# Eighteen fixed places for expert weights, a shorter routing, first projection before the norm, and the last two expert sets interleaved

### What does this kernel compute?

```python
def rms_norm(x, w, eps=RMS_EPS):
    xf = x.astype(jnp.float32)
    y = xf * lax.rsqrt(jnp.mean(xf * xf, axis=-1, keepdims=True) + eps)
    return (y * w.astype(jnp.float32)).astype(x.dtype)

# trunk
hn = rms_norm(h, norm1_w[l])
proj = hn @ w_in[l]                       # (256, 1024) @ (1024, 2816)
...                                       # four mixers, per-group norm
h = h + mixed @ w_out[l]
h = h + hier_moe(rms_norm(h, norm2_w[l]), ...)
...                                       # final rms_norm

def hier_moe(h, coarse_w, coarse_b, fine_w, fine_b, w_gate, w_up, w_down):
    """Two-level routing: top-1 expert group, then top-2 SwiGLU experts within it."""
    B, T, D = h.shape
    xt = h.reshape(B * T, D)
    coarse = (xt @ coarse_w + coarse_b).astype(jnp.float32)
    p_coarse = jax.nn.softmax(coarse, axis=-1)
    gsel = jnp.argmax(coarse, axis=-1)
    g_onehot = jax.nn.one_hot(gsel, MOE_GROUPS, dtype=jnp.float32)
    p_g = jnp.sum(p_coarse * g_onehot, axis=-1, keepdims=True)
    fine = (jnp.einsum('nd,gde->nge', xt, fine_w) + fine_b).astype(jnp.float32)
    fine_sel = jnp.einsum('ng,nge->ne', g_onehot, fine)
    top_v, top_i = lax.top_k(fine_sel, MOE_TOPK)
    w_top = p_g * jax.nn.softmax(top_v, axis=-1)
    expert_ids = gsel[:, None] * MOE_PER_GROUP + top_i
    combine = jnp.einsum('nk,nke->ne', w_top,
                         jax.nn.one_hot(expert_ids, N_EXPERTS, dtype=jnp.float32)).astype(xt.dtype)
    y = jnp.zeros_like(xt)
    for e in range(N_EXPERTS):
        he = jax.nn.silu(xt @ w_gate[e]) * (xt @ w_up[e])
        y = y + combine[:, e:e + 1] * (he @ w_down[e])
    return y.reshape(B, T, D)
```

### Which lines change?

- **Places.** Every unit number u = 0 to 5 of a set has a fixed place, so eighteen pieces have room in place of twelve and three more that were used once. The work tiles move into the same tensor, and units 4 and 5 lie partly over them. Unit 5 of the first set is loaded piece by piece: after the output projection, after the copies of the second norm's result, and after the router's products. A later unit waits for the use of the same unit one set earlier.
- **First projection.** Group 0 is multiplied from x times the gain, without the row scale; VectorE applies the scale to the product. The product for the mean square is issued between the two halves of group 0. One square moves from VectorE to ScalarE, and parts of VectorE's table work move behind the token shifts.
- **Routing.** Fewer VectorE instructions stand between the counts and the first one-hot matrix; the fourth slot of a set without an overfull expert is handled otherwise. The gathered tokens are copied out in two halves, each as soon as its products are done, and each gate unit waits only for its half.
- **End.** Gate and up of the last set are computed before the down products of the set before it. The last down weights come by halves of the output columns (rows of 512 values, where they were whole rows of the piece), the second half in two parts, and the last scatter, the residual sums and the squares go by the same halves.

Memory: the places of the weights and what else lives there:

```diff
+EARLY = 4 * NB * (SEQ + 1) + 4 * NB * SEQ
+FAR = 4104
...
-        spread = sb("spread", [P, 8192 + 4 * NB * (SEQ + 1) + 4 * NB * SEQ])
-        work = sb("work", [P, 18, 512])
+        spread = sb("spread", [P, 8192 + EARLY + 18 * 512])
+        work = spread[:, 8192 + EARLY:].rearrange("p (n t) -> p n t", t=512)
...
+        x_plain = ring[:, 22528:24576].rearrange("p (c t) -> p c t", c=DC)
...
-        PWT = spread[:, 4096:4352]
-        junk = spread[:, 4352:5376]
-        def piece(n, x):
-            if n == LATE:
-                a = (5632, 8192, 10240)[x]
-                return spread[:, a:a + PIECE]
-            a = home(n) * UNIT + x * PIECE
-            return ring[:, a:a + PIECE]
+        PWT = lxp[:, :, :].rearrange("p b t -> p (b t)")[:, 0:256]
+        junk = w(0, 2)
+        hT_end = w(8).rearrange("p (c s) -> p c s", c=FC)
+        PWT_end = w(9)[:, 0:256]
+        LAST = SETS - 1
+        def unit_home(n):
+            u = n % 6
+            return (ring, u * UNIT) if u < RING else (spread, FAR + (u - RING) * UNIT)
         def piece_cols(n, x, a, b):
-            return piece(n, x)[:, a:b]
+            t, o = unit_home(n)
+            return t[:, o + x * PIECE + a:o + x * PIECE + b]
         def chosen_cols(n, steps, a, b):
-            if n == LATE:
-                return spread[:, bass.ds(steps + (5632 + a), b - a)]
-            return ring[:, bass.ds(steps + (home(n) * UNIT + a), b - a)]
+            t, o = unit_home(n)
+            return t[:, bass.ds(steps + (o + a), b - a)]
```

The weight loads (SyncE queue):

```diff
+            def load_piece(n, x):
+                t, u = n // 6, n % 6
+                src = (wg_d, wg_d, wu_d, wu_d, wd_d, wd_d)[u]
+                sp.dma_start(piece_cols(n, x, 0, PIECE), src[expert(members(t)[x]), :, (u % 2) * PIECE:(u % 2 + 1) * PIECE]).then_inc(unit_full[u], 16)
             def load_unit(n):
-                t, u = n // 6, n % 6
-                for x, k in enumerate(members(t)):
-                    src = (wg_d, wg_d, wu_d, wu_d, wd_d, wd_d)[u]
-                    sp.dma_start(piece(n, x), src[expert(k), :, (u % 2) * PIECE:(u % 2 + 1) * PIECE]).then_inc(
-                        late_full if n == LATE else unit_full[home(n)], 16)
-            for n in range(LATE - 1):
+                for x in range(len(members(n // 6))):
+                    load_piece(n, x)
+            for n in range(RING - 1):
                 sp.wait_ge(proj_mm, 3 * n + 3)
                 load_unit(n)
...
             sp.wait_ge(s5_y, 4)
             sp.dma_start(wo, w_out.rearrange("(c p) n -> p c n", p=P)).then_inc(s_wout, 16)
-            load_unit(LATE - 1)
+            load_unit(RING - 1)
             sp.wait_ge(mg_sq, 3)
             sp.dma_start(hN, x.rearrange("(b p) d -> p b d", p=P)).then_inc(s_xnat, 16)
...
             sp.dma_start(fw, final_w.partition_broadcast(P)).then_inc(s_rows, 16)
             sp.wait_ge(wo_mm, 4)
-            load_unit(LATE)
-            for n in range(LATE + 1, UNITS):
-                sp.wait_ge(unit_used[occupant(n) % 6], occupant(n) // 6 + 1)
+            load_unit(RING)
+            load_piece(RING + 1, 0)
+            sp.wait_ge(x2c_kept, 2)
+            load_piece(RING + 1, 1)
+            sp.wait_ge(logit_mm, 2)
+            load_piece(RING + 1, 2)
+            for n in (*range(6, 6 * LAST - 2), *range(6 * LAST, 6 * LAST + 4), 6 * LAST - 2, 6 * LAST - 1):
+                sp.wait_ge(unit_used[n % 6], n // 6)
                 load_unit(n)
-            sp.wait_ge(routed, 1)
+            for half in range(2):
+                n = 6 * LAST + 4 + half
+                sp.wait_ge(unit_used[n % 6], LAST)
+                for c, arrives in (((0, 4), unit_full[4]),) if half == 0 else (((0, 2), unit_full[5]), ((2, 4), end_full)):
+                    for j, k in enumerate(members(LAST)):
+                        sp.dma_start(piece_cols(n, j, c[0] * 512, c[1] * 512).rearrange("p (c d) -> p c d", d=512),
+                                     wd_rows[expert(k), :, c[0]:c[1], half * 512:(half + 1) * 512]).then_inc(arrives, 16)
+            sp.wait_ge(routed, 2)
```

TensorE, front:

```diff
-            pe.wait_ge(sq_dve, 1)
-            i = mm(ps[2][:, 0:SEQ], ones[:, :], w(0)[:, 0:SEQ], start=True, stop=True)
-            i.then_inc(ms_mm, 1)
...
-                    if g == 0 and b == 0:
-                        pe.wait_ge(xn_ready, c + 1)
+                    if g <= 1 and b == 0:
+                        pe.wait_ge(xn_ready, DC * g + c + 1)
                     i = mm(ps[g % 2][:, b * SEQ:(b + 1) * SEQ], win(g)[:, c, b * P:(b + 1) * P],
-                           xT_t[:, c, :], start=c == 0, stop=c == DC - 1)
+                           (x_plain if g == 0 else xT_t)[:, c, :], start=c == 0, stop=c == DC - 1)
...
+                if g == 0:
+                    pe.wait_ge(sq_dve, 1)
+                    mm(ps[2][:, 0:SEQ], ones[:, :], w(0)[:, 0:SEQ], start=True, stop=True).then_inc(ms_mm, 1)
```

TensorE, experts:

```diff
-                i.then_inc(gath_mm, 1)
-            def scatter(last=False):
+                    if c % 4 == 3:
+                        i.then_inc(gath_mm, 1)
...
+            def scatter_end(n):
+                for tb in range(TB):
+                    mm(ps[2 * tb + n], PWT_end[:, tb * P:(tb + 1) * P], Yb[:, n * 512:(n + 1) * 512],
+                       start=False, stop=False, skip_group_check=True).then_inc(y_mm, 1)
...
-                    pe.wait_ge(*((late_full, 48) if n == LATE else (unit_full[home(n)], arrived(n))))
+                    pe.wait_ge(unit_full[u], arrived(n))
+                    if u < 2:
+                        pe.wait_ge(xg_kept, t * 2 + u + 1)
...
+            def experts(t):
+                steps = pe.value_load(step_i[:, t:t + 1], min_val=0, max_val=2 * PIECE)
+                gates(t, steps)
+                if t:
+                    scatter_set(t - 1)
+                else:
+                    pe.wait_ge(routed, 2)
+                products(uB, t, 2, steps)
+                pe.wait_ge(p_ready, t + 2)
+                gather()
+                hidden(t)
+                if t == LAST - 1:
+                    gates(LAST, None)
+                    pe.wait_ge(pwt_k, LAST + 1)
+                    products(uB, LAST, 2, None)
+                    hidden(LAST)
                 pe.wait_ge(ht_k, t + 2)
-                if t < SETS - 1:
-                    pe.wait_ge(xg_kept, t * 2 + 4)
-                products((d0, d1), t, 4, steps, late)
+                pe.wait_ge(xg_kept, t * 2 + 4)
+                products((d0, d1), t, 4, steps)
             pe.wait_ge(routed, 1)
-            for t in range(SETS):
+            for t in range(LAST):
                 experts(t)
-            pe.wait_ge(y_k, 2 * SETS + 2)
-            pe.wait_ge(pwt_k, SETS + 1)
-            scatter(last=True)
+            scatter_set(LAST - 1)
+            pe.wait_ge(ht_k, LAST + 2)
+            for half in range(2):
+                n = 6 * LAST + 4 + half
+                pe.wait_ge(unit_full[4 + half], arrived(n))
+                for c in range(FC):
+                    if half and c == 2:
+                        pe.wait_ge(end_full, 32)
+                    for k in range(2):
+                        rows = slice(2 * TILE * k, 2 * TILE * k + 2 * TILE)
+                        m_ = mm((d0, d1)[half][rows, :], hT_end[:, c, rows], piece_cols(n, k, c * 512, (c + 1) * 512), start=c == 0, stop=c == FC - 1)
+                m_.then_inc(unit_used[4 + half], 1)
+                if half:
+                    pe.wait_ge(pwt_k, LAST + 2)
+                    for q in range(2):
+                        pe.wait_ge(y_k, 2 * LAST + 3 + q)
+                        scatter_end(q)
```

ScalarE:

```diff
+            def keep_xg(t):
                 for q in range(2):
+                    act.wait_ge(gath_mm, t * 2 + q + 1)
                     A.copy(xg[:, 4 * q:4 * q + 4, :].rearrange("p c s -> p (c s)"), ps[6 + q]).then_inc(xg_kept, 1)
...
+            with act.Fori(0, LAST - 1) as t:
+                silu(t)
+                keep_xg(t + 1)
+                keep_y(t)
+            silu(LAST - 1)
+            keep_xg(LAST)
+            act.wait_ge(h_k, LAST)
+            silu(LAST)
+            keep_y(LAST - 1)
+            act.wait_ge(unit_used[4], SETS)
+            A.copy(Yb[:, 0:512], ps[6]).then_inc(y_k, 1)
+            act.wait_ge(unit_used[5], SETS)
+            A.copy(Yb[:, 512:1024], ps[7]).then_inc(y_k, 1)
...
-                row_rstd(tb, True)
+                act.wait_ge(ysum, tb + 1)
+                row_half(tb, 0)
+                row_first(tb)
+            for tb in range(TB):
+                act.wait_ge(ysum, tb + 3)
+                row_half(tb, 1)
+                row_rstd(tb)
```

VectorE, front:

```diff
-            dve.wait_ge(s_x, 16)
-            link(tt(w(2, 2), xs[:, 1024:2048], xs[:, 1024:2048], MUL))
-            dve.wait_ge(sq_act, 1)
+            dve.wait_ge(s_par, 16)
+            dve.wait_ge(s_x0, 16)
+            for c in range(DC):
+                if c == DC // 2:
+                    dve.wait_ge(s_x, 16)
```

(111 more changed lines are left out.)

84 lines of the change are left out of this document (24 added, 60 removed).

### What did one profiled run look like?

The page is one execution under the profiler, slowest core; times in us unless marked ns, Lnnn a source line. Parts: engine busy times, 40 slices in busy tenths (PEclk is TensorE's granted clock), DMA queues, the critical chain, the costliest instruction groups (busy, mean ns, idle before and its releaser), DMA issues.

```text
span 728.6 us, 10012 instructions
## 1 busy us (share of the span) xinstructions
PE 572.1 (79%) x4286; PEld 289.0 (40%) x4286; DVE 224.8 (31%) x431; ACT 106.9 (15%) x189; POOL 22.8 (3%) x59
## 2 busy tenths in 40 slices
PE   0999999767788799788767777677976778768885
PEld 0888887445443554232312323123231232313231
DVE  7985479956962711010100101001010010101013
ACT  2123331116301401010000100001000010000103
POOL 2260000000000000000000000000000000000000
PEclk9999999897789889998989999899898998989998
DMA  8942140037102339999999999999999999999991
GB/s 340 390 174 96 81 163 19 23 111 295 59 1 77 164 138 423 422 421 419 422 422 418 422 424 419 421 423 419 421 422 421 420 423 420 421 421 420 421 379 65
DMA packets 32315, 223.29 MB, mean 306 GB/s; under 512 B 3600, under 2 KB 3728, under 8 KB 6288
## 3 DMA queue, kind: packets, MB, share of 16 engines
q1 hardware_dynamic: 32272, 222.65, 74.3%
HBM read 221.59 MB, written 1.05 MB: 306 GB/s over the span
## 4 chain that ended last, share of the span: by engine, by line
DMA 47%; PE 38%; DVE 10%; ACT 2%; SPq 2%; issue 1%; DVEq 0%; ACTq 0%
DMA ring<-in_w_up 16%; DMA ring<-in_w_gate 16%; DMA ring<-in_w_down 14%; PE banks L625 11%; PE banks L986 11%; PE banks L839 4%; PE banks L990 2%; PE banks L956 1%; PE banks L743 1%; SPq L450 1%; DMA xs<-in_xT 1%; DVE spread L1500 1%; PE banks L821 1%; PE banks L963 1%; PE banks L934 1%
## 5 line engine op out<-in xcount | busy, mean ns | idle before, releaser
L986 PE MATMUL banks<-ring,spread 128*32 (+1 forms) x1888 | 249.1, 676 | 97.6 <-DMA ring<-in_w_gate 45.2
L986 PEld LDWEIGHTS banks<-ring,spread 128*32 128x32 f32 x1888 | 64.3, 122 | 274.4 <-issue 244.7
L625 PE MATMUL banks<-xs,ring 128*128 128x256 f32 x352 | 81.7, 391 | 5.5 <-DVE xs L1359 5.5
L1772 DVE TENSOR_TENSOR spread<-kept_hq,work 128x256 f32<-128x256 f32 x23 | 9.7, 421 | 234.9 <-PE banks L986 212.0
L625 PEld LDWEIGHTS banks<-xs,ring 128*128 128x128 f32 x352 | 68.2, 196 | 18.4 <-issue 8.8
L1808 DVE TENSOR_TENSOR spread<-banks,spread 128x512 f32<-128x512 f32 x11 | 11.6, 1058 | 148.9 <-PE banks L986 139.3
L963 PE MATMUL banks<-spread 128*128 128x512 f32 x88 | 40.7, 605 | 1.2 <-ACT spread L1267 1.2
L1255 ACT COPY spread<-banks 128x512 f32<-128x512 f32 x22 | 11.8, 589 | 192.6 <-PE banks L956 192.6
L956 PE MATMUL banks<-spread,sml 128*128 128x128 f32 x176 | 36.9, 293 | 3.5 <-DVE spread L1772 3.5
L956 PE MATMUL banks<-spread,work 128*128 128x128 f32 x176 | 35.7, 286 | 0.0
L956 PEld LDWEIGHTS banks<-spread,sml 128*128 128x128 f32 x176 | 28.4, 203 | 12.2 <-issue 8.6
(11 more groups left out here) (406 smaller groups left out, 493.0 us busy)
## 6 DMA issues: line engine op xcount, KB each, us to landing
ring<-in_w_gate SPq DMA_DIRECT2D x64, 1024.0 KB, 20.9
ring<-in_w_up SPq DMA_DIRECT2D x64, 1024.0 KB, 20.3
ring<-in_w_down SPq DMA_DIRECT2D x61, 1024.0 KB, 20.9
ring<-in_w_in SPq DMA_DIRECT2D x11, 1024.0 KB, 18.3
spread<-in_w_out SPq DMA_DIRECT2D x1, 4096.0 KB, 14.4
spread<-in_w_down SPq DMA_DIRECT2D x3, 1024.0 KB, 7.1
xs<-in_xT SPq DMA_DIRECT2D x2, 512.0 KB, 4.7
xs<-in_x SPq DMA_DIRECT2D x1, 1024.0 KB, 6.0
```

The costliest lines, as they stand in the source:

```text
L625: i = mm(ps[g % 2][:, b * SEQ:(b + 1) * SEQ], win(g)[:, c, b * P:(b + 1) * P], xT_t[:, c, :], start=c == 0, stop=c == DC - 1)
L986: m_ = mm(out_bank[rows, :], lhs[:, c, rows], wt, start=c == 0, stop=c == last, tile_position=(0, TILE * k))
L1772: return tt(dst.rearrange("p b (x s) -> p b x s", x=4), iota32.unsqueeze(1).unsqueeze(1).broadcast_to([P, TB, 4, TILE]), rt[:, 128:224].re ...
```

### How long did it take before?

| | before |
|---|---|
| time, median of 3 (lowest to highest) | 731.25 us (730.52 to 732.28) |
| profiled execution: time, span | 730.33 us, 728.6 us |
| TensorE busy | 572.1 us (79%) |
| VectorE busy | 224.8 us (31%) |
| ScalarE busy | 106.9 us (15%) |
| read from HBM | 221.59 MB |
| chain that ended last, by engine | DMA 47%, PE 38%, DVE 10% |

### Did it help?

The edit saved 2.4% of the run time.

The changed kernel takes 713.6 us (median of 4, 713.14 to 714.09) against 730.94 us before (4 runs beside it): a ratio of 0.9759, 95% interval 0.9746 to 0.9772, or 17.3 us less. On a second occasion it took 713.17 us against 731.11 us. The profiled execution took 713.77 us, its span is 712.1 us (before: 730.33 and 728.6).

The account below looks back on a forecast made before the run. It took TensorE to bound the front and full transfers at 420 GB/s the expert stage; 8.5 + 2.5 + 7.5 + 3 = 21.5 us off 731.25 gave about 710 us, 704 to 719 us eight times in ten.

Parts of the forecast that it names:

- the danger that was named: Expert stage: new places or piecewise loads hold transfers below 400 GB/s, 22 us more, about 733 us; chance of slower 0.03.
- Front, 8.5 us expected: First projections: group 0 no longer waits for the norm, starting near 9 us in place of 18.58 us; 8.5 us kept.
- Routing, 2.5 us expected: Before the gate products: some seven small VectorE instructions leave the path, only the first copy stays ahead; 2.5 us.
- Places, 7.5 us expected: Before the expert transfers restart: three more pieces land in the idle stretch, at 2.5 us each; 7.5 us.
- End, 3 us gained expected: After the last byte: only the last quarter of down products left, 5 us, less 2 us for shorter rows and waits.

### Why was the prediction nearly right, and where it missed?

The prediction was 710 us, within 704 to 719 us; the kernel takes 713.6 us. It read the kernel as a front bound by TensorE, followed by a stage in which the transfers run full at 420 GB/s, and took the gain as four terms: an earlier start of the projections, a shorter way through the routing, three weight pieces fetched before the stage, and a shorter end.

The main cause of the measured 17.3 us is an earlier restart of the weight transfers, and fewer bytes left at that point. The transfers restart at 255.82 us in place of 265.65 us, which is 9.8 us, and have three pieces less to bring at 2.5 us each. Putting the old front back alone brings the kernel to 721.63 us; fetching the three pieces only after the restart, 720.07 us; putting the old routing and the joint copies back, 717.3 us. Each costs what that part gives: 8.0, 6.5 and, against 713.17 us on the same occasion, 4.1 us. The transfers of the expert stage ran at 420 GB/s before and at 421 GB/s after, so the danger that was named, a rate below 400 GB/s with the new places, did not come. (Its price of 22 us would have given 732 us, and not the 733 us that was stated.)

- **Front, 8.5 us expected.** Right: 8.0 to 8.5 us by undoing it, and 8.1 us in the traces at the end of the third projection group (34.4 us for 42.5 us). Group 0 started at 10.55 us and not at the estimated 9 us, for which no row was named; its weights landed only then. VectorE was said to have enough idle time to follow, and it had.
- **Routing, 2.5 us expected.** Mechanism right, size too small: 4.1 us by putting the old routing and the joint copies back. The 2.5 us took 1.07 us as one copy, where the row has it for both together, and left the first copy ahead of the gate products; in fact TensorE now waits for neither (busy for 5.40 of 5.40 us). The VectorE instructions gave 1.5 us. The rest is 2.6 us: the stop for the copies, 1.36 us, and a better clock in the gather, which was not in the prediction. The same gather products took 5.40 us in one and 6.60 us in the other, with the clock at the lower level (1.2 GHz) for more of the time in the second; ahead of them TensorE had stood still for 2.03 us in the first and for 3.55 us in the second.
- **Places, 7.5 us expected.** Right within the spread: with the three pieces fetched only after the restart, 6.5 to 6.9 us more in time and 8.0 to 8.2 us more in the trace.
- **End, 3 us gained expected.** This is the step that failed. It held that after the last byte only the last quarter of the down products would be left, 5 us saved, less 2 us for shorter rows and waits. Measured from the restart to the end, with 7.5 us taken off for the bytes, the old end leaves 455.4 us and the new one 456.3 to 456.5 us: a loss of about 1 us. Putting the old end back made the kernel faster, 711.62 us. The last byte is not what the end waits for. Nor was it in the kernel before, as its own chain of what ended last shows (start, duration):

```profile
672.14 20.62 DMA ring<-in_w_gate
692.80 3.65 PE banks L990 x16
696.46 3.63 PE banks L963 x8
700.09 7.04 PE banks L990 x32
...
709.75 7.11 PE banks L990 x32
```

The last transfer in it is that of a gate unit, landed at 692.8 us. From there it is 24 us to the end of the last down product, TensorE's own work but for 1.7 us of VectorE's, with no wait for weights. The 7 us of down products that the prediction saw behind the last byte were the last link of that chain, and weights that come sooner could not shorten it.

In the changed kernel the chain is this. Behind the landing of the last full down unit at 685.34 us stand 3.64 us of its products, 1.19 us in which TensorE waits for copies, 3.70 us of scatter and 7.09 us of the last down products, while the last weights are in place near 696.4 us (issued by 690.96 us, 5.4 us to land) and the last quarter of the products starts near 699 us. By moving gate and up of the last set ahead, the change moved the scatter of the tenth set, and its second down unit, behind. The 3.2 us in which the transfers had no free place fall into the same stretch, but cost nothing: no product waited for what came after them. The 2 us set aside for shorter rows and waits were not what was lost either.
- **The same error in the first theory of the cause.** With the two sets in order again and the halves kept, 706 to 709 us were expected, and 710.92 us measured. TensorE then has 24 us of its own work after the second gate unit of the last set, more than the 20 us of transfers still to come. The end of this kernel belongs to TensorE in all three forms tried. (Only with three pieces more to fetch after the restart did it wait for the last weights, for 0.38 us.) What the halves bring in that order is 0.8 us in the trace.

The terms put together, each by undoing its part alone: against the changed kernel of the first occasion 8.0 + 3.7 + 6.5 - 2.0 = 16.2 us of the 17.3 us measured, against that of the second 8.5 + 4.1 + 6.9 - 1.6 = 17.9 us of 17.9 us. So the terms add up within about 1 us. That the forecast missed by only 3.6 us is in part luck: the end was 4 to 5 us worse than expected, and the routing gave 1.6 us more than expected.

One loss had no term at all. In the traces the front gives 8.1 us and the routing 4.1 us (from the first VectorE instruction after the counts to the restart, 14.62 us before and 10.54 us now), but the restart comes only 9.8 us earlier. Most of the 2.4 us between lies in two stretches in which the same products took longer: 80 of the mixers' products with their waits took 8.81 us in place of 7.26 us at a granted clock of 0.81 in place of 1.00, and the transposes and router products 7.45 us in place of 6.82 us, at 0.73 in place of 0.94. Between two fixed products of the first stretch lie 6.87 us before and 8.2 to 9.8 us in all seven traces of the changed kernel and its variants, so this is hardly chance; which part of the change brings it was not settled.

The page "TensorE: Matmul & The Clock Gate" of the Trainium skill, section "What's actually happening", says that the watch over TensorE's activity runs freely and is not reset when a kernel starts, so that a kernel can meet a change of clock at different points. The traces agree that it differs between executions: with one and the same program up to there, the transposes and router products took 6.57 us at a granted clock of 0.97 in one and 7.45 us at 0.73 in another. That is about half of what sets these two apart at the restart, 254.16 and 255.82 us; the rest was there when the third projection group ended, at 33.6 and 34.4 us.

### What carries over to other kernels?

Where a stage is bound by transfers, look for the moment at which they restart and for the bytes that can be fetched before it; both went into the time nearly one for one here. Before reordering the end of such a stage, add up what each engine still has to do after the last wait for a transfer: if TensorE's own sum is longer than what is left to fetch, the arrival of the last byte is the wrong thing to shorten. Here the chain of the kernel before already showed it: 24 us of TensorE behind the last transfer in it. Compare the part ahead of the restart and the part behind it separately; the second repeated here within 0.2 us where the end was left alone, the first only within 2.8 us (restarts from 254.16 to 256.93 us in kernels alike up to there).

### What did the runs show of the hardware?

- The time from the restart to the end was 456.28, 456.28, 456.47 and 456.46 us in four kernels with the new end and the three early pieces. Their granted clocks from 290 to 640 us were all 0.90, so this repetition says nothing on what another clock would do. Within one trace the transfers moved 421 GB/s at a granted clock of 0.91, of 0.87 and of 0.95. In the front the clock does show: the same gather products took 5.40 us, or 6.60 us where more of them ran at the lower level.
- Rows of 2 KB moved at 391 GB/s from 685.3 to 690 us of the changed kernel and at 370 GB/s from 690 to 695 us, with the transfer engines at their full busy share (1.03 and 1.02). With the last sets in order, the rate fell to 392 GB/s between 680 and 685 us, where rows of 2 KB follow the last whole pieces, and whole pieces moved at 419 GB/s in the kernel with the old end:

```profile
680.00:685.00 5.00, 5.00 (x21) 1.54 (x21) 0.00 (x0) 0.00 (x0) 0.00 (x0) 1.00 1.03 392
```
```profile
680.00:685.00 5.00, 5.00 (x23) 1.61 (x23) 0.00 (x0) 0.00 (x0) 0.00 (x0) 1.00 1.01 419
```

- The page "DMA: Bandwidth & Descriptors" of the Trainium skill, section "Specifications", has 512 bytes as the least transfer for the full rate. These rows are four times as long and fell 7 to 12% short of the 421 GB/s of whole pieces, so here the measurement decides. Half of these bytes also come in smaller loads (512 KB in place of 1 MB), and no run separates that from the length of the rows. It cost nothing, as TensorE set the end.
